# An RG-LRU and HGRN2 block on eight cores: squares and row sums deferred into the third slab, and three swaps of order

**Profiler page.** The page is one execution under the profiler, slowest core; times in us unless marked ns, Lnnn a source line. Parts: engine busy times, 40 slices in busy tenths (PEclk is TensorE's granted clock), DMA queues, the critical chain, the costliest instruction groups (busy, mean ns, idle before and its releaser), DMA issues.

```text
span 439.1 us, 5800 instructions; the slowest of 8 cores (433.7 to 439.1 us)
## 1 busy us (share of the span) xinstructions
PE 418.4 (95%) x2452; PEld 367.6 (84%) x2452; DVE 245.4 (56%) x225; ACT 244.8 (56%) x224; POOL 184.9 (42%) x108
## 2 busy tenths in 40 slices
PE   6989999999999999899999599999999999899994
PEld 5766888888888999788999488999888989899783
DVE  1697876579679667029641014511154272989952
ACT  4694265984992990699441425723156465468531
POOL 2203268784776579276590840443604423000000
PEclk9998999999999999999999799999999999999999
DMA  6932212202122122211202250220411301954301
GB/s 170 315 142 96 96 23 102 80 39 97 48 96 97 48 97 96 97 28 69 97 0 98 96 193 0 96 98 0 143 51 56 137 1 58 333 185 182 106 0 48
DMA packets 7608, 41.83 MB, mean 95 GB/s; under 512 B 1184, under 2 KB 1696, under 8 KB 4128
## 3 DMA queue, kind: packets, MB, share of 16 engines
q1 hardware_dynamic: 7440, 41.47, 27.3%
q10 hardware_dynamic: 144, 0.00, 0.0%
HBM read 40.95 MB, written 0.52 MB: 94 GB/s over the span
## 4 chain that ended last, share of the span: by engine, by line
PE 84%; DVE 4%; DMA 3%; ACT 3%; issue 3%; SPq 2%; POOL 1%; DVEq 0%; ACTq 0%
PE prod L1204 33%; PE prod L1214 18%; PE mix L1256 10%; PE mix L1214 7%; PE prod L1397 4%; DMA TH<-xT 3%; PE mix L1204 2%; PE mix L1281 2%; PE prod L1392 2%; DVE HS L901 1%; PE mix L1294 1%; PE mix L1272 1%; POOL lo L379 1%; PE prod L1144 1%; PE prod L1281 1%
## 5 line engine op out<-in xcount | busy, mean ns | idle before, releaser
L379 POOL TENSOR_TENSOR lo<-raw,hi 128x2048 fp32r<-128x2048 f32 x14 | 66.3, 4740 | 85.2 <-ACT hi L501 85.2
L1204 PE MATMUL prod<-xh,hi 128*128 128x512 f32 x208 | 82.5, 397 | 4.7 <-POOL lo L379 4.7
L1204 PE MATMUL prod<-xl,hi 128*128 128x512 f32 x208 | 82.0, 394 | 0.0
L1204 PE MATMUL prod<-xh,lo 128*128 128x512 f32 x208 | 81.9, 394 | 0.0
L1214 PE MATMUL prod<-hi,xh 128*128 128x256 f32 x256 | 73.3, 286 | 0.0
L1214 PE MATMUL prod<-hi,xl 128*128 128x256 f32 x256 | 72.5, 283 | 0.0
L1214 PE MATMUL prod<-lo,xh 128*128 128x256 f32 x256 | 72.5, 283 | 0.0
L501 ACT ACTIVATE hi<-raw 128x2048 fp32r<-128x2048 f32 x23 | 43.8, 1903 | 29.4 <-DMA raw<-pairs 17.5
L1204 PEld LDWEIGHTS prod<-xh,hi 128*128 128x128 f32 x208 | 39.8, 191 | 13.0 <-issue 4.9
L1214 PEld LDWEIGHTS prod<-hi,xh 128*128 128x128 f32 x256 | 49.1, 192 | 0.1
L1214 PEld LDWEIGHTS prod<-hi,xl 128*128 128x128 f32 x256 | 49.2, 192 | 0.0
(11 more groups left out here) (222 smaller groups left out, 858.2 us busy)
## 6 DMA issues: line engine op xcount, KB each, us to landing
raw<-pairs SPq DMA_DIRECT2D x23, 1024.0 KB, 5.0
WO<-w_out SPq DMA_DIRECT2D x4, 2048.0 KB, 10.3
raw<-gates SPq DMA_DIRECT2D x4, 512.0 KB, 3.7
XC<-xT SPq DMA_DIRECT2D x3, 512.0 KB, 14.2
I<-xT SPq DMA_DIRECT2D x2, 512.0 KB, 12.0
raw<-pairs SPq DMA_DIRECT2D x2, 256.0 KB, 6.6
R<-xT SPq DMA_DIRECT2D x2, 256.0 KB, 5.9
R<-xT SPq DMA_DIRECT2D x1, 512.0 KB, 6.8
```

The costliest lines, as they stand in the source:

```text
L379: TT(lo[s][:], pair_view(raw[e % RAWS]), hi[s][:], ALU.subtract).then_inc(w_low_pool, 1)
L1204: ins = M(bank(g)[:, half * HALF:(half + 1) * HALF], w[:, i % 2, k], u[:, half, k], start=(first and k == 0), stop=(last and k == KD - 1))
```

**Timings so far.**

| what | value |
|---|---|
| median of 3 timed runs | 439.2 us (439.04 to 462.92) |
| the profiled execution | 440.83 us, span of its slowest core 439.1 us |
| spans of the 8 cores | 433.7 to 439.1 us |
| busy share of the slowest core (core 6) | PE 95%, PE weight load 84%, DVE 56%, ACT 56%, POOL 42% |
| DMA | 41.83 MB in 7608 packets |

**Task.**

```python
u = rmsnorm(h, pre_norm_w[layer])              # u = x * rsqrt(mean(x*x) + eps) * w
p = jnp.einsum('bsd,de->bse', u, w_in[layer])  # (1024, 1024) x (1024, 6144)
lru_x, lru_gate, q, f_raw, v, hgrn_gate = jnp.split(p, split_at, axis=-1)
xc = causal_depthwise_conv(lru_x, conv_w[layer], conv_b[layer])   # 4 taps
y_lru = rg_lru(xc, ...) * jax.nn.silu(lru_gate)
...
y = jnp.einsum('bsm,md->bsd', jnp.concatenate([y_lru.astype(dt), y_hgrn], axis=-1), w_out[layer])
h = h + rmsnorm(y, post_norm_w[layer]).astype(dt)
```

**Change tried.** It has these parts:

- **Squares.** Only x tiles 0 to 2 are squared whole beside `first_products`; tile 3 follows in halves, and tiles 4 to 7 in halves after the last `xh` and after the high parts of the second pair. `square_sums` moves from before the last k into the middle of the third slab, one semaphore for each half; `first_products` then runs through all k alike.
- **Third slab (X2).** A function of its own, `third_product`: for each half of the tokens first all high by high products, then low by high, then those with the low weights. It can begin when the high part of its weights is done, as pair 1 gets a high part in two halves (`pair1_high`), and low parts on POOL alone.
- **Columns.** `rstd_columns` is gone: PE makes one column (`own_rstd_column`), and DVE makes the other seven by a product with the identity and a reduction (`history_columns`) in block 0.
- **Order.** `quarter(0)` goes before slab X3. `ENTRIES` has q0 ahead of G0. On POOL the LRU constants come ahead of the low parts of G0 and of `conv_low(0)`. On ACT and DVE the parameter steps move to the beginning.
- **DMA.** `par` and `fresh` go from SP's queue to ACT's. The second piece of the weights stays behind x tile 1, the third comes behind x tile 3 rather than 2. `WARM` is 17, not 10.
- **Three later swaps.** One high part moves from the end of block 2 into the gates of block 3 (ACT); one goes ahead of the copy into QO (ACT); `keys_t(6)` goes ahead of `quarter(10)` (PE).

```diff
--- before.py
+++ after.py
...
-ENTRIES = [("X", 0), ("X", 1), ("G", 0), ("q", 0), ("X", 2), ("q", 1), ("G", 1), ("X", 3), ("q", 2), ("G", 2),
+ENTRIES = [("X", 0), ("X", 1), ("q", 0), ("G", 0), ("X", 2), ("q", 1), ("G", 1), ("X", 3), ("q", 2), ("G", 2),
...
-WARM = 10
-
-SHARED = [1] + [ENTRY[nj] for nj in (("X", 2), ("q", 1), ("X", 3), ("q", 2), ("V", 0), ("q", 3), ("q", 10), ("q", 11))]
+WARM = 17
...
+PIECE_BEHIND = {1: 1, 3: 2}
+
+FULL_SQUARES = 3
...
                 eng.wait_ge(piece_low_pool, len(PIECES))
                 eng.wait_ge(piece_low_dve, len(PIECES))
                 return
+            if e == 1:
+                eng.wait_ge(pair1_low, 1)
             eng.wait_ge(w_low_pool, e)
...
                     sp.dma_start(stage[0][:, cs], xT[0][:, cs]).then_inc((x_landed[0], x_late_landed)[h], 16)
                 for k in range(1, KD):
                     sp.dma_start(stage[k][:], xT[k]).then_inc(x_landed[k], 16)
-                    if k < len(PIECES):
-                        load_piece(k)
-                    if k == 3:
-                        sp.dma_start(par[:], par_d).then_inc(params_landed, 16)
-                        sp.dma_start(fresh[:], fresh_d).then_inc(params_landed, 16)
+                    if k in PIECE_BEHIND:
+                        load_piece(PIECE_BEHIND[k])
                 load(1)
...
-                low_part(1)
+                pool.wait_ge(pair1_high, 1)
+                low_slab(pool, 1, 0, SLOT[1]).then_inc(pair1_low, 1)
+                pool.wait_ge(w_high, 1)
+                low_slab(pool, 1, 1, SLOT[1]).then_inc(w_low_pool, 1)
                 low_part(2)
+                lru_constants()
+                low_part(3)
                 conv_low(0)
-                low_part(3)
-                lru_constants()
                 low_part(4)
...
                 act.dma_start(pnw[:], pnw_d).then_inc(pnw_landed, 16)
+                act.dma_start(par[:], par_d).then_inc(params_landed, 16)
+                act.dma_start(fresh[:], fresh_d).then_inc(params_landed, 16)
                 table(LOG_EXP)
...
+                def square(k, half):
+                    t = slice(half * HALF, (half + 1) * HALF)
+                    act.wait_ge(squares_added, 1 if k == FULL_SQUARES else squares_count(k - 1, half))
+                    A(mix[1][:, t], stage[k][:, t], ACT.Square).then_inc(x_squared, 1)
+
                 high_piece(0)
+                act.wait_ge(param_step, 4)
+                A(der[:, TMP + 0], der[:, TMP + 0], ACT.Exp).then_inc(param_exps, 1)
+                A(der[:, TMP + 1], der[:, TMP + 1], ACT.Exp).then_inc(param_exps, 1)
+                A(der[:, TMP + 2], der[:, TMP + 2], ACT.Exp, scale=-1.0).then_inc(param_exps, 1)
                 act.wait_ge(pnw_landed, 16)
...
+                        if k in PIECE_BEHIND:
+                            high_piece(PIECE_BEHIND[k])
+                    if k < FULL_SQUARES:
+                        A((mix[k % 2] if k else ssum)[:], stage[k][:], ACT.Square).then_inc(x_squared, 1)
+                    elif k == FULL_SQUARES:
+                        square(k, 0)
+                        square(k, 1)
+
+                nxt[0] = 2
+                act.wait_ge(raw_landed[1], 16)
+                for j, done in enumerate((pair1_high, w_high)):
+                    A(hi[SLOT[1]][:, j], pair_view(raw[1])[:, j], ACT.Copy).then_inc(done, 1)
+                for k in range(FULL_SQUARES + 1, KD):
+                    for half in range(2):
+                        square(k, half)
                 high_part()
 
-                act.wait_ge(square_sums_done, 1)
                 act.wait_ge(pool_step, 4)
                 for half in range(2):
                     t = slice(half * HALF, (half + 1) * HALF)
+                    act.wait_ge(square_sums_done, half + 1)
                     A(rstd_b[:, t], mix[1][:, t], ACT.Ln, scale=1.0 / D, bias=eps_c[:]).then_inc(rstd_log, 1)
                     act.wait_ge(rstd_log, half + 1)
                     A(rstd_b[:, t], rstd_b[:, t], ACT.Exp, scale=-0.5).then_inc(rstd_ready, 1)
...
-                    lru_gates(2 * b + 1, not last)
+                    lru_gates(2 * b + 1, True)
...
-                        if b == NB - 2:
-                            high_part()
...
                     if p == 0:
+                        high_part()
                         act.wait_ge(gate_transposed, 1)
                         A(QO[:], mix[0][:], ACT.Copy).then_inc(queries_ready, 1)
-                        high_part()
...
-                def token_columns():
-
+                def own_column():
                     dve.wait_ge(rstd_cols_done, 1)
-                    V_.tensor_copy(rst[:], mix[1][:, 0:KD]).then_inc(rstd_cols_ready, 1)
+                    V_.tensor_copy(rst[:, KD - 1:KD], mix[1][:, 0:1]).then_inc(rstd_cols_ready, 1)
+
+                def history_columns():
+
+                    diag = HS[:, 0:HIST].rearrange("p (c t) -> p c t", t=P)
+                    TT(diag, rstd_b[:, 0:HIST].rearrange("p (c t) -> p c t", t=P),
+                       ident[:].unsqueeze(1).to_broadcast([P, NHT, P]), ALU.mult).then_inc(rstd_diag, 1)
+                    dve.wait_ge(rstd_diag, 1)
+                    V_.tensor_reduce(rst[:, 0:NHT], diag, mybir.AxisListType.X, ALU.add).then_inc(rstd_cols_ready, 1)
...
+                def add_squares(k, half=0):
+
+                    t = slice(0, T) if k < FULL_SQUARES else slice(half * HALF, (half + 1) * HALF)
+                    dve.wait_ge(x_squared, squares_count(k, half) + 1)
                     if k > 1:
-                        dve.wait_ge(squares_added, k - 1)
-                    TT(ssum[:], mix[k % 2][:], ssum[:], ALU.add).then_inc(squares_added, 1)
+                        dve.wait_ge(squares_added, squares_count(k - 1, half))
+                    TT(ssum[:, t], mix[0 if k == 2 else 1][:, t], ssum[:, t], ALU.add).then_inc(squares_added, 1)
...
                 low_piece(dve, 0, 0).then_inc(piece_low_dve, 1)
+                exp_operands()
...
-                add_squares(KD - 1)
-                low_part(1)
-                exp_operands()
+                for k in range(FULL_SQUARES, KD):
+                    for half in range(2):
+                        add_squares(k, half)
                 scaled(0)
+                scaled(1)
                 taps(0)
-                lower_bounds()
-                scaled(1)
+                scaled(2)
                 taps(1)
-                scaled(2)
-                token_columns()
+                own_column()
+                quarter(0)
                 taps(2)
                 conv_low(1)
                 scaled(3)
-                quarter(0)
                 taps(3)
...
                     if b < NB - 1:
+                        low_part(SHARED[2 * b])
                         low_part(SHARED[2 * b + 1])
-                        low_part(SHARED[2 * b + 2])
                         conv_low(2 * b + 3)
+                    if b == 0:
+                        history_columns()
...
                     for k in range(KD):
-                        if k == KD - 1:
-                            square_sums()
...
                 def square_sums():
-                    pe.wait_ge(squares_added, KD - 1)
                     pe.wait_ge(pool_step, 4)
                     for half in range(2):
                         t = slice(half * HALF, (half + 1) * HALF)
-                        ins = M(mix[1][:, t], ones1[:], ssum[:, t], start=True, stop=True)
-                    ins.then_inc(square_sums_done, 1)
-
-                def rstd_columns():
+                        pe.wait_ge(squares_added, squares_count(KD - 1, half))
+                        M(mix[1][:, t], ones1[:], ssum[:, t], start=True, stop=True).then_inc(square_sums_done, 1)
+
+                def third_product():
+
+                    wh, wl = slot(1)
+                    pe.wait_ge(pair1_high, 1)
+                    pe.wait_ge(squares_added, squares_count(FULL_SQUARES - 1, 0))
+                    for half in range(2):
+                        if half:
+                            square_sums()
+                        for w, u in ((wh, xh), (wh, xl), (wl, xh)):
+                            if w is wl and half == 0:
+                                pe.wait_ge(pair1_low, 1)
+                            for k in range(KD):
+                                ins = M(bank(2)[:, half * HALF:(half + 1) * HALF], w[:, 0, k], u[:, half, k],
+                                        start=(w is wh and u is xh and k == 0), stop=(w is wl and k == KD - 1))
+                    ins.then_inc(prod_done, 1)
...
 
                     pe.wait_ge(rstd_ready, 2)
-                    for c in range(KD):
-                        ins = M(mix[1][:, c:c + 1], rstd_b[:, c_[c]], ident[:, 0:1], start=True, stop=True)
-                    ins.then_inc(rstd_cols_done, 1)
+                    M(mix[1][:, 0:1], rstd_b[:, c_[KD - 1]], ident[:, 0:1], start=True,
```

(32 more changed lines are left out.)

39 lines of the change are left out of this document (14 added, 25 removed).

**Estimate beforehand.** PE was taken as the bound nearly throughout; core 5: 437.4 - 3.2 + 0.4 - 7.7 - 0.5 - 2.3 = 424.1 us; span to profiled execution +1.7, to median -1.6: 424 us, range 420 to 429.

**Outcome.** The edit saved 2.3% of the run time.

| what | before | after |
|---|---|---|
| median of the timed runs on one chip | 439.12 us | 428.75 us (428.7 to 428.97) |
| ratio | 1 | 0.9765, 95% interval 0.9752 to 0.9779 |
| the profiled execution | 440.83 us | 428.97 us |
| spans of the 8 cores | 433.7 to 439.1 us | 421.1 to 426.9 us |
| busy share of PE, slowest core | 95% | 97% |

The kernel is faster by 10.4 us, or 2.35%. The prediction said 424.0 us with a range up to 429, so the time lies at the upper end of the range, 4.7 us above the number. An execution far above the others of its kernel, as the 462.92 us of the kernel before, is left out of every ratio.

What follows compares the result with a forecast made beforehand.

Steps and rivals of the forecast that it cites:

- Opening, -3.2 us: PE on core 5 up to the third slab: without the sums, k=7 ends at 35.46, not 38.70, saving 3.2 us.
- I take the first value: nothing is late: Parameters on ACT's queue at the start: land like the norm weights (1.6 us), not like fresh (12.8 us); cost nothing.
- ACT's wait: Sign at the start that the prediction is wrong: ACT's first xh waits for the parameters instead of x.
- Handoffs, +0.4 us (bounds 0 to 3): Before X3 and before the gates: PE waits for taps and xcl, +0.4 us for both places, bounds 0 to 3.
- handoffs late: Rival: PE waits before X3 or before the gates at the upper bounds, 3 to 5 us: 428 us, chance 0.17.
- `history_columns` ... nothing on PE follows it closely: nothing.: DVE in block 0: two passes take 2.6 us where DVE waits for ACT's decays; no cost to PE.
- WARM, nothing on late cores: Seven more dummies at the start: core 5's idle shrinks to 2 to 4 us, still starts slowly; nothing, other bound -2.4 us.
- late cores start warm: Rival at the first products: core 5 gains 2.4 us more and the cores lie level: 421.5 us, chance 0.17.
- Swaps, -7.7, -0.5 and -2.3 us: F1's high part ahead of the QO copy -7.7; block 2's high part into block 3 -0.5; seventh head's transpose earlier -2.3.
- Core 6 at 422.1 us: Core 6's span: opening -6.9 us, with k=7 ending at 33.1, plus handoffs and the same swaps, from 439.1 to 422.1 us.
- span to median: Whole run: profiled execution 1.7 us above its span, median of timed runs 1.6 us under the profiled one.

Runs made afterwards that it cites:

- Runs 1: Changed kernel with DVE's steps on the parameters behind x tile 3 and ACT's exponentials behind the last xh, DMAs still on ACT's queue: 427.78 us, ratio 0.9738.
- Run 2: Changed kernel with DVE's parameter steps behind x tile 3, ACT's exponentials behind the last xh, par and fresh issued by SP behind x tile 3: 426.69 us.
- run 10: Changed kernel with parameters issued by SyncE behind x tile 7, their steps behind the last x tile, and history_columns between block 0's shared low parts: ratio 0.9687.
- Run 9: Changed kernel with history_columns on DVE moved between the two shared low parts of block 0, from behind conv_low(3): 427.15 us, ratio 0.972.
- run 8: Changed kernel with WARM = 40, forty dummy products instead of 17: 427.69 us, ratio 0.9735.
- Run 4: Kernel before with the three later swaps alone, its opening left as it was: 428.16 us, ratio 0.9748.

**Why the prediction came out as it did.**

It said faster, by the right mechanisms in the second half, and was 4.7 us too low. By its own sum for core 5 (424.1 us of span, 426.8 measured):

- **Opening, -3.2 us.** The sums left the path as described: 24.36 us from the first product to the third slab against 24.30 forecast. Right.
- **"I take the first value: nothing is late" (the parameters), 0 us.** This step failed: 13.56 - 11.16 = **2.4 us**. The prediction saw both prices, 1.6 us of `pnw` and 12.8 us of `fresh`, named ACT's wait as the sign that it was wrong, and priced it at up to 6 us only from the second; it took the lower value for three transfers because it was measured for the first of them. What landed in 6.4 and 9.7 us was the second and the third in that queue. Runs 1 and 2 give 1.2 and 2.2 us back. The page "DMA: Bandwidth & Descriptors" of the Trainium skill, section Queues, rings and completion order, says that an engine alternates between the rows it has work for, packet by packet; the trace agrees so far as the parameters didn't stand behind all of SP's transfers (28 us), and disagrees with the conclusion that was drawn, that they would land like a transfer on an empty queue.
- **Handoffs, +0.4 us (bounds 0 to 3).** From the third slab to the gates 26.65 us, against 26.54 before; the prediction's terms gave 26.7. No wait was there. Right, and the rival "handoffs late" did not come. The room is small all the same: on the early core of run 10 PE waits 1.4 us in this stretch.
- **"`history_columns` ... nothing on PE follows it closely: nothing."** This step failed too: sized 2.6 us by the pace of the taps, it took 3.29 + 1.09 = **4.4 us**, since its first pass met a POOL subtraction that had begun before it, and it stood ahead of the factors' squares, for which ACT waited 2.87 us. PE paid 0.63 + 0.37 = **1.0 us** two slabs later. Run 9 takes it away. The page "GPSIMD Engine Reference" of the Trainium skill, section Key points, says that GpSimd shares its interfaces to on-chip memory with VectorE, in contention with VectorE operations of two inputs there; the trace agrees, as `xcl`'s subtraction took 3.00 us when POOL's had begun first, and POOL's 3.39 instead of 2.42 when DVE's had.
- **WARM, nothing on late cores.** The number held, but not by its own reasoning. The idle time was to shrink to 2 to 4 us, and on core 5 it grew to 6.5, as the parameters kept the first product back; so the changed kernel does not test the forecast. Run 2 comes nearer to it: of four cores that idled 3.0 to 3.8 us one began at half clock and three at full, and the three fell back within their first twelve products. The rival "late cores start warm" did not come with 17 dummies, and run 8 shows what it would have taken.
- **Swaps, -7.7, -0.5 and -2.3 us.** Measured one by one 6.8, 0.4 and 2.4, the smallest within its error. Run 4 has 11.0 for the three together. From the gates on core 5 gained 9.9 us, which with the 1.0 of `history_columns` makes 10.9 for the three, against 10.5. Right.
- **Core 6 at 422.1 us.** It took 425.9. Its first product came at 12.96 instead of 8.31 before, and its third slab began at 36.91, 3.8 us after the 33.1 that was forecast. The same step, the parameters, is behind it.

That makes 424.1 + 2.4 + 1.0 - 0.7 = 426.8, where the -0.7 are the handoffs (0.3 less than their term) and the swaps (0.4 more). The rest, 1.9 us, is from **span to median**: the prediction took off 1.6 us, the distance of before's profiled run to its median, so that median and span came out equal. After the change the profiled run was typical (428.97 against a median of 428.75) and 2.1 us longer than its span. The 440.83 us of before was a single execution somewhat above the others, and its excess was counted as a fixed step.

Experiment 4 puts it together: the opening removes 3.2 us and gives 2.4 + 1.0 back, and nothing is left of it. The losses were not in its nature, as run 10 shows.

**What to carry to other kernels.**

When an edit moves small transfers to an idle queue, price each by its place in that queue and by what other queues move at the time, and ask which engine will wait for the last of them: here three steps on eight columns held up the first product. When a step moves onto an engine "in its idle time", read that time from the row just at its place, count what stands behind it and whether another engine works beside it. And when a start-up is made equal on all cores, look at the next transfer that they will then all ask for together; here that it costs time is a suspicion and not shown.

**What the runs showed of the hardware that was not expected.**

- **A 4 KB transfer on a queue of its own took 6.7 to 9.8 us to land** on the eight cores when it was third there and SP's queue was moving megabytes (182 to 218 GB/s on core 1 between 5 and 11 us), and the first on that queue 1.6 to 2.2 us.
- **Of two overlapping elementwise operations on DVE and POOL the one that began later was drawn out:** DVE's subtraction of 128x1024 took 3.00 us when POOL's had begun 0.5 us before it, and 1.33 when it began 0.2 us ahead of POOL's, which then took 3.39 instead of 2.42.
- **The w_out transfers (2 MB each) vary by core and run:** medians of 9.9 to 12.2 us over the cores with 40 dummies, 9.2 to 11.5 in the changed kernel and 9.2 to 11.8 with the swaps alone. Whether cores in step lengthen them is open: the first issues lie 2.0, 5.8 and 2.0 us apart in these three.
- **An idle time before a product and its clock:** after 6.49 us of idle the first twelve products of core 5 went at 1.06 us for two, the lower of the two clock levels (1.2 of 2.4 GHz); after 3.12 us on core 0 they went at 0.62 (below). Twelve products at the lower level cost 2.3 us. The idle time alone does not decide: core 3, after 2.92 us, ran its first six at the lower level, and core 7, after 4.23 us, began at the upper one (0.70 for its first two).

```profile
10.43 0.70 PE L1181 MATMUL prod<-xh,hi 128*128 128x512 f32 x2 [3.12 <-ACT xh L614]
10.96 0.63 PE L1181 MATMUL prod<-xh,lo 128*128 128x512 f32 x2
```
```profile
10.69 1.19 PE L1181 MATMUL prod<-xh,hi 128*128 128x512 f32 x2 [2.92 <-ACT xh L614]
```
